# Loading W_o from ScalarE's DMA queue, three reorderings ahead of head 0, and TensorE sums for every token tile of the last LayerNorm

**Profile.** The page is one execution under the profiler, slowest core; times in us unless marked ns, Lnnn a source line. Parts: engine busy times, 40 slices in busy tenths (PEclk is TensorE's granted clock), DMA queues, the critical chain, the costliest instruction groups (busy, mean ns, idle before and its releaser), DMA issues.

```text
span 1146.7 us, 15378 instructions
## 1 busy us (share of the span) xinstructions
PE 1027.3 (90%) x4526; PEld 708.9 (62%) x4527; DVE 749.3 (65%) x1005; ACT 434.2 (38%) x693; POOL 339.2 (30%) x305
## 2 busy tenths in 40 slices
PE   0999899999999999999699983899999999999971
PEld 0766566666666666665378862677777777777530
DVE  8289554555555554554478888777777777777538
ACT  0332433444333443333411102455545555554302
POOL 1000213233222432322323442233333333333227
PEclk9999899999999999999899995899999999999976
DMA  9977000111111111113412236599888977698473
GB/s 346 342 258 231 7 9 16 22 17 26 17 22 24 24 21 17 25 17 102 136 49 74 74 132 248 217 337 349 328 324 311 372 273 269 223 345 335 136 304 146
DMA packets 100565, 187.12 MB, mean 163 GB/s; under 512 B 70322, under 2 KB 70322, under 8 KB 85170
## 3 DMA queue, kind: packets, MB, share of 16 engines
q1 hardware_dynamic: 89876, 169.90, 43.1%
q0 software_dynamic: 10656, 16.80, 4.3%
HBM read 181.21 MB, written 27.33 MB: 182 GB/s over the span
## 4 chain that ended last, share of the span: by engine, by line
PE 79%; DVE 12%; issue 3%; DMA 3%; ACT 2%; SPq 1%; DVEq 0%; POOL 0%; ACTq 0%; POOLq 0%
PE banks L619 74%; PE banks L930 3%; DVE reg_mod L1268 2%; DVE kT_lo L1349 2%; PE banks L629 1%; PE banks L947 1%; DMA qT_hi<-nm 1%; DMA reg_x<-y_rows 1%; PE banks L877 1%; DVE reg_h L1370 1%; DMA reg_mod<-in_b_mod_dram 1%; DVE reg_x L1717 0%; DVE reg_up L1712 0%; DVE bn L1713 0%; PE banks L661 0%
## 5 line engine op out<-in xcount | busy, mean ns | idle before, releaser
L1656 DVE TENSOR_TENSOR wgu_lo<-gu_ring,wgu_hi 128x2048 fp32r<-128x2048 f32 x72 | 164.5, 2286 | 90.0 <-ACT wgu_hi L1209 88.7
L1209 ACT ACTIVATE wgu_hi<-gu_ring 128x2048 fp32r x70 | 134.0, 1915 | 131.2 <-PE banks L619 127.4
L1073 ACT ACTIVATE reg_work<-banks 128x512 f32<-128x512 f32 x192 | 93.3, 488 | 224.2 <-PE banks L619 223.7
L619 PE MATMUL banks<-reg_work 128*65 128x512 f32 (+3 forms) x384 | 155.4, 487 | 0.0
L1359 DVE TENSOR_REDUCE nm<-banks 128x1 fp32r<-128x128 f32 (+7 forms) x128 | 96.1, 756 | 80.9 <-PE banks L619 79.3
L619 PE MATMUL banks<-qT_hi,kT_hi 97*128 97x512 f32 x192 | 121.3, 632 | 12.4 <-DMA qT_hi<-nm 10.7
L619 PE MATMUL banks<-reg_x,reg_work 128*128 x288 | 129.6, 593 | 1.7 <-DVE reg_work L1667 1.7
L619 PE MATMUL banks<-wgu_hi,xgT_hi 128*128 128x512 f32 x288 | 116.7, 405 | 2.8 <-DVE xgT_lo L1646 2.8
L619 PE MATMUL banks<-wgu_hi,xgT_lo 128*128 128x512 f32 x288 | 113.5, 394 | 0.0
L619 PE MATMUL banks<-wgu_lo,xgT_hi 128*128 128x512 f32 x288 | 112.6, 391 | 0.0
L619 PEld LDWEIGHTS banks<-reg_x,reg_work 128*128 128x128 f32 x288 | 52.0, 190 | 53.6 <-issue 53.6
(11 more groups left out here) (311 smaller groups left out, 2019.1 us busy)
## 6 DMA issues: line engine op xcount, KB each, us to landing
gu_ring<-in_w_gate_dram SPq DMA_DIRECT2D x32, 1024.0 KB, 6.6
gu_ring<-in_w_up_dram SPq DMA_DIRECT2D x32, 1024.0 KB, 9.2
reg_x<-in_w_down_dram SPq DMA_DIRECT2D x32, 1024.0 KB, 9.9
reg_up<-in_w_mod_dram SPq DMA_DIRECT2D x16, 1024.0 KB, 6.8
reg_x<-in_x_dram SPq DMA_DIRECT2D x2, 2048.0 KB, 14.1
reg_klo<-in_w_mod_dram SPq DMA_DIRECT2D x4, 1024.0 KB, 6.3
reg_work<-in_w_mod_dram SPq DMA_DIRECT2D x4, 1024.0 KB, 5.1
reg_work<-inv_rows SPq DMA_DIRECT2D x32, 128.0 KB, 3.8
```

The lines of the kernel that those rows point to most:

```text
L619: return nc.tensor.matmul(o, a, b, start=start, stop=stop, skip_group_check=True)
L1073: nc.scalar.activation(probs[c % 4][:, 0:w], PS[:, 2 + c % 4, 0:w], ACT.Exp).then_inc(exp_done, 1)
L1209: nc.scalar.activation(wgu_hi[half][:], raw[:, :, half * 4:half * 4 + 4, :], ACT.Copy).then_inc(gu_hi, 1)
L1656: dve_.tensor_tensor(wgu_lo[half][:], raw[:, :, half * 4:half * 4 + 4, :], wgu_hi[half][:].bitcast(F32), ALU.subtract).then_inc(gu_lo, 1)
```

**Starting point.**

- median of 3 runs: 1146.67 us
- the profiled execution: 1148.63 us, its span 1146.7 us
- TensorE busy: 1027.3 us (90%)
- VectorE busy: 749.3 us (65%)
- ScalarE busy: 434.2 us (38%)
- GpSimd busy: 339.2 us (30%)
- chain that ended last: TensorE 79%, VectorE 12%, DMA 3%
- TensorE's waits from 110 to 200 us: 4.0 us for the normalised latents of the last tile, 1.3 us for `wq_lo`, 1.7 us for the V copies ahead of head 0
- granted clock 535 to 542.5 us: 1.00
- granted clock 553.5 to 557 us: 0.51 (7 matmuls); 1.00 after 557 us
- granted clock 1094 to 1104 us: 0.50; 0.69 from 1104 to 1108 us, 1.00 from 1108 to 1120 us
- SyncE's issue of W_in (128 x 8 rows): 7.41 us; of half of x (128 x 4 rows) 0.44 and 3.19 us

**Reference program.**

```python
# attention half
h = x * (1.0 + sc1) + sh1
z = h @ w_in                                  # 1024 -> 384 + 256 + 32
q_lat, kv_lat = rms_norm(z[:, :384]), rms_norm(z[:, 384:640])
k_rope = rope(z[:, 640:])
q  = q_lat @ w_uq                             # 16 heads x (64 + 32)
kv = kv_lat @ w_ukv                           # 16 heads x (64 k + 64 v)
o  = softmax(causal(q @ k.T * scale)) @ v     # per head
y  = o.reshape(S, 1024) @ w_o
x  = layer_norm(ALPHA * x + (1.0 + g1) * y, ln_g[0], ln_b[0])
# expert half: y = sum over the two chosen experts of
#   gate_weight * (silu(t @ w_gate[e]) * (t @ w_up[e])) @ w_down[e]
x  = layer_norm(ALPHA * x + (1.0 + g2) * y, ln_g[1], ln_b[1])
```

**Modification.** W_o is loaded by one DMA of 4 MB from ScalarE's queue, at chunk 6 of head 14, and SyncE issues none of it. Ahead of head 0, the transposes of the sine table come before the last latent tile's, ScalarE rounds the first weights of q and k before that tile's statistics and GpSimd forms their low parts before the rope of k, and TensorE's wait for the V copies moves from before head 0 into its chunk 2, with the order of the score banks turned to 4, 5, 2, 3. In the last stage TensorE sums every tile: `xa` of tiles 0 to 2 before `y_all`, of tile 3 behind it; from tile 4 on a tile takes the banks of the tile four before, when VectorE has read them (`weighed`); even tiles add `ya` and `yb`, odd tiles the `ya` to which GpSimd has added `yb`.

```diff
@@ -503,13 +503,7 @@
                         sp.dma_start(qT_hi[np_][QH:QH + 1, t * P:(t + 1) * P].bitcast(F32).rearrange("o (p c) -> o p c", c=1),
                                      nm[:, t:t + 1].bitcast(F32)).then_inc(row_out[half], 16)
-            def load_wo(ks, here):
-                for k in ks if here else ():
-                    sp.wait_ge(vh_out, H)
-                    sp.dma_start(wo_sb[:, k, :], w_o[0, k * P:(k + 1) * P, :]).then_inc(ld_wo, 16)
-            def head(h, first, odd_next, wq_left, wk_left, pair, nxt=True, wo=False):
+            def head(h, first, odd_next, wq_left, wk_left, pair, nxt=True):
                 if wq_left:
                     sp.wait_ge(wq_rest, h + 2)
                     load_wq(h * QH + 2 * QH)
@@ -520,12 +514,9 @@
                     spread(h - 1, 1)
                 if nxt:
                     max_row(h + 1, 1 if odd_next else 0, 0)
-                load_wo((0, 1, 2), wo)
                 spread(h, 0)
-                load_wo((3, 4, 5), wo)
                 if nxt:
                     max_row(h + 1, 1 if odd_next else 0, 1)
-                load_wo((6, 7), wo)
             max_row(0, 0, 0)
             max_row(0, 0, 1)
@@ -537,7 +528,7 @@
             sp.wait_ge(qp_done, 2 * H)
             sp.dma_start(Ga, ln_g[0, 0:1, :].broadcast_to([P, D])).then_inc(ld_ln, 16)
             sp.dma_start(Ba, ln_b[0, 0:1, :].broadcast_to([P, D])).then_inc(ld_ln, 16)
-            head(H - 2, False, True, False, False, 7, True, True)
+            head(H - 2, False, True, False, False, 7)
             head(H - 1, False, False, False, False, 7, False)
             for t in range(T):
@@ -746,13 +737,16 @@
                 if c in (0, 4):
                     pe.wait_ge(q_rest, h * 2 + (1 + half))
                     pe.wait_ge(row_out[half], h * 64 + 64)
-                at = PS[:, 2 + c % 4, 0:w]
+                if isinstance(h, int) and h == 0 and c == 2:
+                    pe.wait_ge(vA_out, 7)
+                    pe.wait_ge(vD_out, 7)
+                at = PS[:, s_bank(c), 0:w]
                 ks, qs = slice(j * P, (j + 1) * P), slice(q0, q0 + w)
                 mm(at, kT_hi[hp][0:QH + 1, ks], qT_hi[hp][0:QH + 1, qs], True, False)
                 mm(at, kT_hi[hp][0:QH, ks], qT_lo[hp][0:QH, qs], False, False)
                 ins = mm(at, kT_lo[hp][0:QH, ks], qT_hi[hp][0:QH, qs], False, not diag)
                 if diag:
-                    ins = mm(PS[:, 2 + c % 4, 0:P], causal_bf[:], ident_bf[:], False, True)
+                    ins = mm(PS[:, s_bank(c), 0:P], causal_bf[:], ident_bf[:], False, True)
                 ins.then_inc(s_done, 1)
             def values(h, hp, c):
@@ -804,14 +798,13 @@
                     elif not first:
                         values(h - 1, np_, CHUNKS - 2 + c)
-            zn_tile(T - 1)
             pe.wait_ge(trig_done, 1)
             pe.wait_ge(z_out, T)
             for half in range(2):
                 for t in range(4):
                     ins = nc.tensor.transpose(PS[0:2 * ROPE, 2 + half, t * P:(t + 1) * P], turn_tab[:, half * 4 + t, :], ident[:])
             ins.then_inc(tab_turned, 1)
+            zn_tile(T - 1)
             pe.wait_ge(wq_rest, 1)
             pe.wait_ge(znT_out, T)
             pe.wait_ge(zlo_out, T)
@@ -834,8 +827,6 @@
                         pe.wait_ge(krT_out, 2)
                     rough(0, 0, i, 0)
                     i += 1
-            pe.wait_ge(vA_out, 7)
-            pe.wait_ge(vD_out, 7)
             pe.wait_ge(krT_lo, 2)
             pe.wait_ge(ones_out, 1)
             head(0, 0, True, True, None)
@@ -980,15 +971,27 @@
             down(rounds, 1)
+            def sum_term(t, term, first, last):
+                for half in range(2):
+                    ins = mm(PS[:, 2 * (t % 4) + half, :], ident[:], term[:, half * 512:(half + 1) * 512], first, last)
+                return ins
             pe.wait_ge(xa_done, T)
+            for t in range(3):
+                sum_term(t, xa[:, t, :], True, False)
             pe.wait_ge(y_all, 1)
-            for t in range(0, T, 2):
-                for n, term in enumerate((xa[:, t, :], ya[t], yb[t])):
-                    if n == 1:
-                        pe.wait_ge(ld_y[t], 32)
-                    for half in range(2):
-                        ins = mm(PS[:, t + half, :], ident[:], term[:, half * 512:(half + 1) * 512], n == 0, n == 2)
-                ins.then_inc(summed, 1)
+            sum_term(3, xa[:, 3, :], True, False)
+            for t in range(T):
+                if t >= 4:
+                    pe.wait_ge(weighed, t - 3)
+                    sum_term(t, xa[:, t, :], True, False)
+                if t % 2 == 0:
+                    pe.wait_ge(ld_y[t], 32)
+                    sum_term(t, ya[t], False, False)
+                    sum_term(t, yb[t], False, True).then_inc(summed, 1)
+                else:
+                    pe.wait_ge(added, t // 2 + 1)
+                    sum_term(t, ya[t], False, True).then_inc(summed, 1)
         @block.scalar
@@ -1010,8 +1013,20 @@
                 ins = nc.scalar.activation(turn_tab[:, :, at0:at0 + HR], angle[:], ACT.Sin, scale=sign)
             ins.then_inc(trig_done, 1)
             act.wait_ge(ld_small, 16 * 6)
+            def split_wq(n):
+                act.wait_ge(ld_wq, n * 48 + 48)
+                nc.scalar.activation(wq_hi[:], wq_raw, ACT.Copy).then_inc(wq_split, 1)
+            def split_wk(p):
+                act.wait_ge(ld_wk, p * 32 + 32)
+                nc.scalar.activation(wk_hi[:], wk_raw, ACT.Copy).then_inc(wk_split, 1)
             for t in range(T):
+                if t == T - 1:
+                    split_wq(0)
+                    split_wk(0)
                 act.wait_ge(z_out, t + 1)
                 nc.scalar.activation(sq_junk, zs[t % 2][:, 0:QL], ACT.Square, scale=QL ** -0.5, accum_out=ms[:, t, 0:1]).then_inc(ms_done, 1)
                 act.wait_ge(ms_done, 2 * t + 1)
@@ -1028,14 +1043,6 @@
                     ins = nc.scalar.activation(dst, src, ACT.Copy, scale=gw)
                 ins.then_inc(znT_out, 1)
-            def split_wq(n):
-                act.wait_ge(ld_wq, n * 48 + 48)
-                nc.scalar.activation(wq_hi[:], wq_raw, ACT.Copy).then_inc(wq_split, 1)
-            def split_wk(p):
-                act.wait_ge(ld_wk, p * 32 + 32)
-                nc.scalar.activation(wk_hi[:], wk_raw, ACT.Copy).then_inc(wk_split, 1)
             def q_hi(n, np_, half):
                 cols = slice(half * 512, (half + 1) * 512)
                 act.wait_ge(q_roped, n * 2 + (half + 1))
@@ -1070,7 +1077,7 @@
                 act.wait_ge(s_done, h * CHUNKS + (c + 1))
                 if not (isinstance(h, int) and h == 0 and c < 4):
                     act.wait_ge(pv_done, h * CHUNKS + (c - 3))
-                nc.scalar.activation(probs[c % 4][:, 0:w], PS[:, 2 + c % 4, 0:w], ACT.Exp).then_inc(exp_done, 1)
+                nc.scalar.activation(probs[c % 4][:, 0:w], PS[:, s_bank(c), 0:w], ACT.Exp).then_inc(exp_done, 1)
             def head(h, hp, first, nxt, pair, wq_left, wk_left, pair_next):
                 n, np_ = h + 1, 1 - hp
@@ -1089,6 +1096,9 @@
                             if not first:
                                 act.wait_ge(pv_done, h * CHUNKS)
                             v_head(n, np_)
+                        if c == 6 and isinstance(h, int) and h == H - 2:
+                            act.wait_ge(vh_out, H)
+                            act.dma_start(wo_sb, w_o[0].rearrange("(k p) n -> p k n", p=P)).then_inc(ld_wo, 16)
                         if c == 7 and wq_left:
                             act.wait_ge(qp_done, n * 2 + 2)
                             act.wait_ge(ld_wq, n * 48 + 96)
@@ -1097,7 +1107,7 @@
                             split_wk(pair_next)
                     else:
                         if c == 3:
-                            act.wait_ge(ld_wo, 16 * KD)
+                            act.wait_ge(ld_wo, 16)
                             act.wait_ge(lo_out, 2 * H)
                             act.wait_ge(q_rest, 2 * H)
                         if 3 <= c < 11:
@@ -1107,8 +1117,6 @@
                     if c == 6:
                         o_copy(h, 0)
-            split_wq(0)
-            split_wk(0)
             act.wait_ge(z_done, T)
             act.wait_ge(ld_wv, 32)
             nc.scalar.activation(wv_hi[:], wv_raw, ACT.Copy).then_inc(wv_split, 1)
@@ -1703,13 +1711,8 @@
             def residual(t):
-                if t % 2 == 0:
-                    dve.wait_ge(summed, t // 2 + 1)
-                    r = PS[:, t:t + 2, :].rearrange("p a n -> p (a n)")
-                else:
-                    dve.wait_ge(added, t // 2 + 1)
-                    r = ya[t]
-                    then(dve_.tensor_tensor(r, r, xa[:, t, :], ALU.add))
+                dve.wait_ge(summed, t + 1)
+                r = PS[:, 2 * (t % 4):2 * (t % 4) + 2, :].rearrange("p a n -> p (a n)")
                 dve_.bn_stats(bn[:, 0, :], r[:, 0:512])
```

(20 more changed lines are left out.)

**After the run.** Run time went down by 0.97%.

The changed kernel takes 1136.82 us (median of 4 runs, 1136.16 to 1137.55) beside 1146.47 us (4 runs, 1145.92 to 1148.86): the ratio is 0.9903, 95% interval 0.9884 to 0.9923, a gain of 9.65 us. The profiled execution took 1137.55 us, its span is 1135.8 us, 10.9 us less than the profiled span before. That execution was the slowest of the four, the one before was near the slowest too.

What follows compares the result with a forecast made beforehand. The prediction took chains at three places as bounds: late row maxima at head 15, the V copies ahead of head 0, the sums in the last stage. 7 + 1 + 5 us gave 13 us saved, so 1134 us, range 1128 to 1141.

Steps and rivals of the forecast that it cites:

- Head 15, forecast 7 us: Head 15: saves 6.5 us of TensorE's stall and about 1.5 us of low clock, less 1 us for ScalarE's issue.
- 6.5 us earlier: Head 15: second-half row maxima go out at about 541.5 instead of 544.2, land near 546.5 to 547, saving 6.5 us.
- low clock behind the old stall: Head 15: about 1.5 us more saved, because the granted clock was 0.51 for 3.5 us behind the stall.
- 3 to 4 us of the stall stay.: Head 15: of TensorE's 10.7 us wait 3 to 4 us remain, the last maximum being ready only at 541.7.
- ScalarE's issue of the 4 MB, forecast 1 us: Head 15's load of W_o: the one issue may hold ScalarE for some us, counted as 1 us of loss.
- The W_in issue of 7.4 us: The load of W_in, which took 7.4 us on SyncE, cited for how long ScalarE's 4 MB issue may hold it.
- Ahead of head 0, forecast 1 us: Ahead of head 0: TensorE's 1.7 us wait for V copies is covered, earlier rounding about even; together 1 us.
- The last stage, forecast 5 us: Last stage: VectorE loses four additions; the last tile is weighed near 1135.5 instead of 1140.5, 5 us, not 9.
- 32 products: Last stage: TensorE has 32 matmuls of 128x512 behind the first landing, 0.86 us each at full clock, 27.5 us.
- The way to the other side: ScalarE's issue blocks 7 us in head 14, clock 0.5 doubles the last sums' 27.5 us: about 1158 us; slower 0.03.

**Why the time came out at 1136.8 us.**

The gain has two causes of about equal weight: W_o is loaded earlier and no longer from among SyncE's small transfers, and the last stage has its sums on TensorE with the products of the residual `xa` made ahead of the wait for the expert results. With W_o's load put back on SyncE's queue alone the kernel took 1141.57 us, 4.75 us more than the changed kernel; with the last stage put back alone it took 1142.17 us, 5.35 us more; with the order ahead of head 0 put back alone it took 1136.07 us, 0.75 us less. 4.75 + 5.35 - 0.75 gives 9.35 us of the 9.65 us measured; the runs of these kernels lie 0.9 to 4.4 us apart, so that the sum closes to 0.3 us is in part luck. The forecast was 1134 us with a range from 1128 to 1141 us; the direction and the range held, but the terms for W_o and for head 0 were too large, and the one for the last stage came out near its size by another way than the forecast gave.

- **Head 15, forecast 7 us, measured 4.75 us.** That the late row maxima of the second query half were the limit and that W_o's load made them late was right. The forecast let TensorE take them up 6.5 us earlier, because they would leave at 541.5 us and land in 3.5 us each. They landed in 3.0 us (median of the four), but left only at 546.0 us. The step that failed kept everything ahead of them as it was. While the 4 MB were in flight (526.7 to 543.7 us) the transfer of the softmax sums, 2 KB, took 11.8 us to land, against 5.1 us before; VectorE stood waiting for it, so the last maximum was made at 543.96 us, and SyncE could not issue the maxima of the second half until 546.0 us. The maxima of the first half took 10.2 us in the median, against 2.0 us before, and held TensorE until 543.5 us.

  Counted from the same product of the head before, TensorE took up the second half 2.4 us earlier than before, not 6.5; the 1.6 us of low clock behind the old stall went, as forecast (1.5 us); together 4.1 us by the traces. In both kernels the rows wait for W_o's traffic: before, they left while pieces were in flight and took 7.5 us; in the changed kernel they left 2.2 us later by the same count, but behind the end of the load. A kernel with no load of W_o had head 15 shorter by 8.0 us than the changed one and by 12.0 us than the one before, with the 2 KB landing in 2.0 us. So loading W_o cost 12 us, of which the change gave back 4; 8 us are still the price of the traffic. The Trainium skill says in "DMA: Bandwidth & Descriptors", section "Issuing engines are not separate DMA queues", that starting DMAs from several engines saves only the sequencer's time of starting them. The trace agrees in this: SyncE's 4.3 us of issuing W_o went, and the small transfers still took up to 12 us beside the load.
- **"3 to 4 us of the stall stay."** TensorE still waited 1.6 + 3.8 + 0.9 us = 6.3 us, two of the three waits in new places. The forecast took the last row maximum, ready at 541.7 us, for a limit of its own. In the kernel before VectorE had already waited 3.4 us for the softmax sums ahead of it; it was made at 543.96 us in the changed kernel and at 535.91 us without the load, where 0.3 us of waiting was left.
- **ScalarE's issue of the 4 MB, forecast 1 us.** The issue took 0.47 us. The W_in issue of 7.4 us was a poor guide; it came behind other loads on its queue, and no run shows what made it long.
- **Ahead of head 0, forecast 1 us, measured nothing** (0.75 us the other way, within the spread of the runs). The forecast held that the wait of 1.7 us for the V copies would be covered. The V copies had not been what ended it: in the kernel before the last of them was done at 169.1 us, VectorE's copy of `kT_lo` behind it at 169.9 us, and TensorE went on at 170.06 us. Head 0 needs that copy at once, and with the V copies out of the way it still waited 1.5 us. The earlier rounding delayed the last latent tile by 1.2 us (0.8 forecast), and the products of q then waited 3.0 us for `kvlat_lo`. In exchange the clock no longer fell to 0.50 from about 171.4 to 174.5 us.
- **The last stage, forecast 5 us, measured 5.35 us in time and 7.0 us in the stage.** All sums on TensorE brought 4.3 to 4.5 us of the stage, since VectorE lost more than 9 us of additions and took up waits for TensorE of about 5 us. The early products of `xa` brought 2.5 to 2.7 us: with them moved behind the wait for the expert results the changed kernel took 1139.38 us. The forecast set 32 products behind the landing of the first expert rows and so took the early ones for done, but it gave them no term of their own, and it kept that landing where it was. The rows were taken up 4.9 us after their first read and not 6.8 us, which is about the 2 us by which the stage gained more than forecast. The early products fill TensorE's idle time of 5.8 us, and the granted clock was still 1.00 when the first expert rows came at 1095.3 us, where it had been 0.50 from 1094 to 1104 us before. Tile 0 was ready to be normalised 10.4 us after the first read of the rows, not 13.4 us. The time says 5.35 us and the stage 7.0 us; which is nearer stays open, as traces of kernels with the same code ahead of the stage reached it up to 1.8 us apart.
- **The way to the other side did not come.** The clock fell during tile 0's sum and was back soon (0.77, then 0.64, then 1.00 from 1101 us), and ScalarE wasn't blocked. The 1158 us given for it do not follow from its own terms either: 7 us and 27.5 us on top of 1134 us are 1168.5 us.

The terms for W_o (2.25 us) and for the order ahead of head 0 (1.75 us) were 4.0 us too large together, the one for the last stage 0.35 us too small; that is 3.65 us by the single changes, and in the whole kernel 3.35 us of the 13 us forecast did not come.

**What to carry to other kernels.**

Moving a large load to another engine's queue freed the queue here, not the transfer engines: before counting a gain, look for small transfers on the critical path that run while it is in flight, and size them by their time beside traffic (11.8 us here, 2.0 us without it). Look too at where the load begins and ends against them: here the second half's maxima landed quickly because the load was over when they left. To issue the one load at another time, or in pieces from ScalarE's queue, was not tried. A product that needs nothing late, like the residual's here, can be made where its engine idles ahead of a wait: it shortens the queue behind the wait and can keep the clock up. With the old sums behind the same early products TensorE then idled 5.4 us, and the clock was 0.50 from 1092 to 1096 us all the same. When a wait is moved or removed, ask what that engine would wait for next; at head 0 it was a copy that ended 0.7 us after the one moved away.

**What was not expected of the hardware.**

- A 2 KB transfer took 11.8 us beside a single 4 MB transfer of another queue, 5.1 and 7.3 us beside pieces of 512 KB of its own queue (kernel before), and 2.0 us in the kernel that loads no W_o. In all five profiles with the single load the softmax sums landed 0.1 to 0.6 us after the 4 MB did; another 2 KB transfer, issued 0.4 us after the load in one of them, took 6.5 us. The Trainium skill, "DMA: Bandwidth & Descriptors", section "Queues, rings and completion order", has each transfer engine take turns between the queues packet by packet; no run here tells whether that or the memory behind it makes the 11.8 us.
- The first expert rows were taken up 6.7 to 6.8 us after the first read in the kernel before and in the changed kernel with the old last stage, and 4.9 us after it in all five kernels that had the early products, the same reads each time (where the products of `xa` alone came later TensorE was still at them when the rows came). In the first 7 us of those reads the DMA view shows a packet of the queue named "instruction" (q8, 0.02 MB) in the three kernels whose products of `xa` came behind y_all, and in none of the five that had them early. Whether it delays the rows was not tried.
- VectorE's addition of two SBUF tiles of 128x1024 took 1.9 to 3.0 us beside GpSimd's sums in the old last stage and 1.22 us where GpSimd was idle or nearly so (the first addition in the kernel with the old sums and the early products; `oT_lo`, same shape, in the output projection, which took 3.3 us beside GpSimd); GpSimd's own sums took 3.33 us beside it and 2.35 us in the new stage, where VectorE reads the sum from PSUM. The Trainium skill, "SBUF — State Buffer", section "Who interferes with whom", has a VectorE instruction with two SBUF inputs contend with GpSimd's reads; the traces agree. GpSimd's last sum of two expert tiles began 36.8 us after the first read before and 29.8 us after it in the changed kernel; how much of that is the shorter sums was not measured.
- Single traces of kernels with the same code ahead of the last stage reached it up to 1.8 us apart, so a difference under 2 us between two profiles in so long a stretch is no evidence here.
